# Attention's suffix sums with a split operand in rounded fp32, and scores packed into three PSUM banks

### What does this kernel compute?

```
def stick_breaking(q, k, v):          # in blocks of 128 queries
    ...
    z = jnp.einsum("bhqd,bhkd->bhqk", qb, kb).astype(jnp.float32) * scale
    causal = s_pos[None, :] < t_pos[:, None]
    log_keep = jnp.where(causal, jax.nn.log_sigmoid(-z), 0.0)
    after = lax.cumsum(log_keep, axis=3, reverse=True) - log_keep
    a = jnp.where(causal, jnp.exp(jax.nn.log_sigmoid(z) + after), 0.0)
    outs.append(jnp.einsum("bhqk,bhkd->bhqd", a.astype(vb.dtype), vb))
    ...
```

### What does the change do?

Scores, which took 384 columns of four PSUM banks, now fill three banks of 512: the first 128 keys of two heads in each of banks 0 and 1, the last 128 keys of all heads in bank 2. For the first three groups the suffix operand is split into a rounded high part (a copy on ScalarE) and a remainder (a subtraction on VectorE), and the sums are ten fp32r products in place of eight fp32 ones; the 0/-1 weights are rounded once, in the first group. The last group keeps an unsplit fp32 operand in the new packing. Mask and shift become two instructions each.

```diff
@@ -124,7 +124,9 @@
 
         ring = sb("ring", [P, SLOTS, 2048])
         resid = sb("resid", [P, NT, D])
+        CONST = nc.sbuf_base
         const = sb("const", [P, C_END])
+        suffix_r = nc.alloc_sbuf_tensor_at("suffix_r", [P, 2, P], F32R, offset=CONST + 4 * C_NSUF)
         vecs = sb("vecs", [P, V_END])
         ffn_gain = sb("ffn_gain", [P, 2, KD])
         bias = sb("bias", [P, 2, 20])
...
@@ -181,8 +183,10 @@
         qT = at(76 * KB, "qT", [P, HG, SEQ])
         vrow = at(80 * KB, "vrow", [P, NT, HG * HD])
         raw = at(84 * KB, "raw", [P, NT, HG, HD])
-        lnk = at(88 * KB, "lnk", [P, HG, ZC])
-        soft = at(94 * KB, "soft", [P, HG, ZC])
+        lnk = at(88 * KB, "lnk", [P, 3, 4 * P])
+        soft = at(94 * KB, "soft", [P, 3, 4 * P])
+        soft_hi = at(88 * KB, "soft_hi", [P, 3, 4 * P], F32R)
+        soft_lo = at(94 * KB, "soft_lo", [P, 3, 4 * P], F32R)
         att = soft
         squares = at(100 * KB, "squares", [P, HG, HD])
         junk_att = at(88 * KB, "junk_att", [P, D])
...
@@ -432,6 +439,22 @@
         def last_y_ps(c, h):
 
             return ps[CAP * h:CAP * h + CAP, 1, 0:HALF] if c % 2 == 0 else ps[CAP * h:CAP * h + CAP, 0, HALF:2 * HALF]
+
+        def first_keys(z, h):
+
+            return z[:, h // 2, (h % 2) * SEQ:(h % 2) * SEQ + SEQ]
+
+        def last_keys(z, h):
+
+            return z[:, 2, h * P:h * P + P]
+
+        def all_first_keys(z):
+
+            return z[:, 0:2, :].rearrange("p b (h c) -> p (b h) c", h=2)
+
+        def all_last_keys(z):
+
+            return z[:, 2, :].rearrange("p (h c) -> p h c", h=HG)
 
         def in_tiles(s, t, c):
 
...
@@ -903,7 +926,7 @@
             def exp_terms(g):
 
                 act.wait_ge(z_done, g + 1)
-                nc.scalar.activation(lnk[:, :, :], ps[:, 0:HG, 0:ZC], ACT.Abs).then_inc(act_step, 1)
+                nc.scalar.activation(lnk[:, :, :], ps[:, 0:3, :], ACT.Abs).then_inc(act_step, 1)
                 act.wait_ge(act_step, 2 * g + 1)
                 nc.scalar.activation(lnk[:, :, :], lnk[:, :, :], ACT.Exp, scale=-1.0).then_inc(act_step, 1)
 
...
@@ -912,8 +935,13 @@
                 act.wait_ge(act_step, 2 * g + 2)
                 nc.scalar.activation(lnk[:, :, :], lnk[:, :, :], ACT.Ln, bias=1.0).then_inc(ln_done, 1)
 
+            def rounded(g):
+
+                act.wait_ge(soft_done, 3 * g + 3)
+                nc.scalar.activation(soft_hi[:, :, :], soft[:, :, :], ACT.Copy).then_inc(soft_hi_done, 1)
+
             def weights(g):
-                act.wait_ge(shift_done, g + 1)
+                act.wait_ge(shift_done, 2 * g + 2)
                 nc.scalar.activation(att[:, :, :], lnk[:, :, :], ACT.Exp).then_inc(att_done, 1)
 
             def square_rows(t):
...
@@ -940,7 +968,13 @@
                 units(4, 5)
                 if first:
                     square_rows(1)
-                units(6, 7, 8, 9)
+                    act.wait_ge(late_loaded, 16)
+                    nc.scalar.activation(suffix_r[:, :, :], const[:, C_NSUF:C_NSUF + 2 * P].rearrange("p (a c) -> p a c", a=2),
+                                         ACT.Copy).then_inc(suffix_done, 1)
+                units(6)
+                if not first:
+                    rounded(G - 1)
+                units(7, 8, 9)
                 if first:
                     act.wait_ge(rs_done, 3)
                 projected(G, 0)
...
@@ -1477,23 +1511,32 @@
             def softplus(g):
 
                 dve.wait_ge(ln_done, g + 1)
-                nc.vector.scalar_tensor_tensor(out=soft[:, :, :], in0=ps[:, 0:HG, 0:ZC], scalar=0.0, in1=lnk[:, :, :],
+                nc.vector.scalar_tensor_tensor(out=soft[:, :, :], in0=ps[:, 0:3, :], scalar=0.0, in1=lnk[:, :, :],
                                                op0=ALU.max, op1=ALU.add).then_inc(soft_done, 1)
 
             def masked(g):
 
                 dve.wait_ge(late_loaded, 16)
-                dve.wait_ge(soft_done, 2 * g + 1)
-                nc.vector.scalar_tensor_tensor(out=soft[:, :, :],
-                                               in0=const[:, C_ADD:C_ADD + ZC].unsqueeze(1).to_broadcast([P, HG, ZC]),
-                                               scalar=0.0, in1=soft[:, :, :], op0=ALU.is_ge,
-                                               op1=ALU.mult).then_inc(soft_done, 1)
+                dve.wait_ge(soft_done, 3 * g + 1)
+                seen = const[:, C_ADD:C_ADD + P].unsqueeze(1).to_broadcast([P, HG, P])
+                for part in (all_first_keys(soft)[:, :, 0:P], all_last_keys(soft)):
+                    nc.vector.scalar_tensor_tensor(out=part, in0=seen, scalar=0.0, in1=part, op0=ALU.is_ge,
+                                                   op1=ALU.mult).then_inc(soft_done, 1)
+
+            def remainder(g):
+
+                dve.wait_ge(soft_hi_done, g + 1)
+                nc.vector.tensor_tensor(soft_lo[:, :, :], soft[:, :, :], soft_hi[:, :, :].bitcast(F32),
+                                        ALU.subtract).then_inc(soft_lo_done, 1)
 
             def shift(g):
 
                 dve.wait_ge(cum_done, g + 1)
-                nc.vector.tensor_tensor(lnk[:, :, :], ps[:, 0:HG, 0:ZC],
-                                        const[:, C_ADD:C_ADD + ZC].unsqueeze(1).to_broadcast([P, HG, ZC]),
+                nc.vector.tensor_tensor(all_first_keys(lnk), all_first_keys(ps),
+                                        const[:, C_ADD:C_ADD + SEQ].unsqueeze(1).to_broadcast([P, HG, SEQ]),
+                                        ALU.add).then_inc(shift_done, 1)
+                nc.vector.tensor_tensor(all_last_keys(lnk), all_last_keys(ps),
+                                        const[:, C_ADD:C_ADD + P].unsqueeze(1).to_broadcast([P, HG, P]),
                                         ALU.add).then_inc(shift_done, 1)
 
             def outputs(g):
...
@@ -1517,7 +1560,10 @@
                     mean_square(2, True)
                 else:
                     masked(G - 1)
-                units(6, 7, 8, 9)
+                units(6, 7)
+                if not first:
+                    remainder(G - 1)
+                units(8, 9)
                 head_squares(G, 0)
                 units(10)
                 head_scale(G, 0)
...
@@ -2116,29 +2162,37 @@
             def scores(g):
                 pe.wait_ge(heads_out, 4 * g + 4)
                 for h in range(HG):
-                    mm(ps[:, h, 0:SEQ], kT[:, h, 0:P], qT[:, h, :], start=True, stop=False, skip_group_check=True)
-                    last = mm(ps[:, h, SEQ:ZC], kT[:, h, P:SEQ], qT[:, h, P:SEQ], start=False, stop=True,
+                    mm(first_keys(ps, h), kT[:, h, 0:P], qT[:, h, :], start=(h % 2 == 0), stop=False, skip_group_check=True)
+                    last = mm(last_keys(ps, h), kT[:, h, P:SEQ], qT[:, h, P:SEQ], start=(h == 0), stop=False,
                               skip_group_check=True)
                 last.then_inc(z_done, 1)
 
-            def suffix_sums(g):
-
-                pe.wait_ge(late_loaded, 16)
-                pe.wait_ge(soft_done, 2 * g + 2)
-                for h in range(HG):
-                    mm(ps[:, h, 0:ZC], const[:, C_NSUF:C_NSUF + P], soft[:, h, :], start=False, stop=False,
-                       skip_group_check=True)
-                    last = mm(ps[:, h, P:SEQ], const[:, C_NONE:C_NONE + P], soft[:, h, SEQ:ZC], start=False, stop=True,
-                              skip_group_check=True)
+            def suffix_sums(g, split=True):
+
+                if split:
+                    pe.wait_ge(suffix_done, 1)
+                    pe.wait_ge(soft_lo_done, g + 1)
+                else:
+                    pe.wait_ge(soft_done, 3 * g + 3)
+                parts_of = (soft_hi, soft_lo) if split else (soft,)
+                weights_of = suffix_r if split else suffix_r[:, :, :].bitcast(F32)
+                for bank in range(3):
+                    for part in parts_of:
+                        mm(ps[:, bank, :], weights_of[:, 0, :], part[:, bank, :], start=False, stop=False, skip_group_check=True)
+                for bank in range(2):
+                    for part in parts_of:
+                        last = mm(ps[:, bank, :].rearrange("p (h c) -> p h c", h=2)[:, :, P:SEQ], weights_of[:, 1, :],
+                                  part[:, 2, bank * SEQ:bank * SEQ + SEQ], start=False, stop=part is parts_of[-1],
+                                  skip_group_check=True)
                 last.then_inc(cum_done, 1)
 
             def mix_values(g):
                 pe.wait_ge(att_done, g + 1)
                 for h in range(HG):
                     c = (h % 2) * SEQ
-                    mm(ps[:, 6 + h // 2, c:c + SEQ], vrow[:, 0, h * P:(h + 1) * P], att[:, h, 0:SEQ], start=True,
+                    mm(ps[:, 6 + h // 2, c:c + SEQ], vrow[:, 0, h * P:(h + 1) * P], first_keys(att, h), start=True,
                        stop=False)
-                    last = mm(ps[:, 6 + h // 2, c + P:c + SEQ], vrow[:, 1, h * P:(h + 1) * P], att[:, h, SEQ:ZC],
```

(10 more changed lines are left out.)

### What does the profiler show before the change?

The page is one execution under the profiler, slowest core; times in us unless marked ns, Lnnn a source line. Parts: engine busy times, 40 slices in busy tenths (PEclk is TensorE's granted clock), DMA queues, the critical chain, the costliest instruction groups (busy, mean ns, idle before and its releaser), DMA issues.

```text
span 1380.7 us, 21741 instructions
## 1 busy us (share of the span) xinstructions
PE 1336.4 (97%) x9081; PEld 761.2 (55%) x9081; DVE 557.0 (40%) x906; ACT 412.3 (30%) x636; POOL 45.6 (3%) x37
## 2 busy tenths in 40 slices
PE   9899999998999999999999999999999999899998
PEld 8544444443344458888888887764434444334443
DVE  5813223232222246666665665561323223122223
ACT  5611111110111136665656575541111111011112
POOL 2200000000000000000000000110000000000000
PEclk9999999999999999999999999999999999999999
DMA  9999999999999999654535545579999999999997
GB/s 358 420 412 421 420 420 421 425 427 428 428 426 425 421 393 374 196 165 160 182 125 189 173 152 183 182 279 376 420 421 420 422 425 426 429 428 427 424 421 287
DMA packets 86223, 480.86 MB, mean 348 GB/s; under 512 B 6402, under 2 KB 6612, under 8 KB 46972
## 3 DMA queue, kind: packets, MB, share of 16 engines
q1 hardware_dynamic: 85708, 476.98, 86.1%
q10 hardware_dynamic: 432, 2.65, 0.5%
HBM read 477.51 MB, written 2.10 MB: 347 GB/s over the span
## 4 chain that ended last, share of the span: by engine, by line
issue 53%; PE 35%; DMA 7%; DVE 2%; POOL 1%; ACT 1%; SPq 1%; POOLq 0%; DVEq 0%; ACTq 0%
PE ps L1833 12%; PE ps L1641 8%; DMA ring<-in_moe_w_up 6%; PE ps L1871 5%; PE ps L1722 2%; PE ps L1887 2%; PE ps L1798 1%; PE ps L1799 1%; POOL head_rs L669 1%; DMA bias_row<-in_moe_b_rt 1%; PE ps L1926 1%; PE ps L1860 0%; DVE ws L1068 0%; PE ps L1662 0%; PE ps L1939 0%
## 5 line engine op out<-in xcount | busy, mean ns | idle before, releaser
L1833 PE MATMUL ps<-ring,xg 128*64 128x512 f32 x1536 | 361.1, 600 | 24.6 <-DMA ring<-in_moe_w_up 19.4
L1641 PE MATMUL ps<-ws,xs 128*128 128x512 f32 x1632 | 382.2, 392 | 2.5 <-DVE ws L1071 1.1
L1641 PEld LDWEIGHTS ps<-ws,xs 128*128 128x128 f32 x1632 | 302.9, 188 | 70.4 <-DVE ws L1071 3.6
L1833 PEld LDWEIGHTS ps<-ring,xg 128*64 128x64 f32 x1536 | 115.1, 138 | 238.0 <-issue 237.7
L1871 PE MATMUL ps<-ring,hidT 128*64 128x512 f32 x800 | 177.3, 595 | 0.0
L1071 DVE SCALAR_TENSOR_TENSOR ws<-ring,vecs,ws 128x512 fp32r<-128x512 f32 x192 | 134.3, 747 | 87.5 <-ACT ws L690 87.5
L1265 DVE TENSOR_TENSOR y_lo<-ps,y_hi 64x512 fp32r<-64x512 f32 x112 | 77.1, 689 | 191.6 <-ACT y_hi L754 188.9
L690 ACT ACTIVATE ws<-ring,vecs 128x512 fp32r<-128x512 f32 x192 | 127.3, 716 | 83.2 <-PE ps L1641 83.1
L745 ACT ACTIVATE silu_g<-ps,slot_scale 64x512 f32<-64x512 f32 x28 | 19.1, 683 | 401.1 <-PE ps L1833 401.1
L1245 DVE TENSOR_TENSOR resid<-resid,ps 128x512 f32<-128x512 f32 x112 | 72.0, 684 | 165.0 <-PE ps L1799 165.0
L754 ACT ACTIVATE y_hi<-ps 64x512 fp32r<-64x512 f32 x112 | 66.2, 591 | 209.2 <-PE ps L1871 207.2
(11 more groups left out here) (201 smaller groups left out, 865.0 us busy)
## 6 DMA issues: line engine op xcount, KB each, us to landing
ring<-in_moe_w_down SPq DMA_DIRECT2D x68, 1024.0 KB, 16.6
ring<-in_moe_w_gate SPq DMA_DIRECT2D x64, 1024.0 KB, 15.9
ring<-in_moe_w_up SPq DMA_DIRECT2D x64, 1024.0 KB, 16.4
ring<-in_moe_w_gate SPq DMA_DIRECT2D x24, 2048.0 KB, 16.4
ring<-in_moe_w_up SPq DMA_DIRECT2D x24, 2048.0 KB, 20.6
ring<-in_moe_w_down SPq DMA_DIRECT2D x24, 2048.0 KB, 19.3
ring<-in_w_kv SPq DMA_DIRECT2D x32, 1024.0 KB, 5.4
ring<-in_w_q SPq DMA_DIRECT2D x16, 1024.0 KB, 5.2
```

Source lines behind the costliest of these rows:

```text
L1641: last = mm(ps[:, bank + t, :], xs[:, px, k, cols], ws[:, b, pw, j, :], start=(first and j == 0 and n == 0), stop=(last_unit and j == 1 an ...
L1833: last = mm(ps[CAP * h:CAP * h + CAP, b, :], xg[:, b, k, :], both[h][:, j, :], start=(k == 0), stop=(k == KD - 1))
```

### How fast was the old version?

| | |
|---|---|
| time before, median of 3 | 1383.72 us (1380.75 to 1383.76) |
| profiled execution | 1382.63 us, span 1380.7 us |
| PE busy | 1336.4 us, 97% |
| DVE busy | 557.0 us, 40% |
| ACT busy | 412.3 us, 30% |
| granted TensorE clock, mean | 0.996 of full |
| high parts of a slice, ACT L690 | 716 ns each, two for a slice |
| low parts of a slice, DVE L1071 | 747 ns each, two for a slice |

### What was predicted before the run?

TensorE was taken to bound the attention groups. Three groups gaining 1.55 us each gave 4.65 us, with 0.2 us of loss allowed in the last group: 1379.3 us, a gain of 4.4 us or 0.32%, range 1377.0 to 1382.5.

### Did it help?

The kernel now needs 0.57% more time.

| | before | after |
|---|---|---|
| time, median of 5 runs | 1382.22 us | 1392.29 us |
| lowest and highest | 1380.75 to 1383.76 | 1388.58 to 1392.94 |
| profiled span | 1380.7 us | 1390.6 us |
| granted TensorE clock, mean | 0.996 | 0.992 |

The change makes the kernel slower: ratio 1.0057, 95% interval 1.0044 to 1.0071, about 10 us. A gain of 4.4 us had been forecast.

What follows compares the result with a forecast made beforehand.

Steps and rivals of the forecast that it cites:

- what is added runs elsewhere: In three attention groups, a rounding pass on ScalarE (1.49 us) and a subtraction on VectorE (about 1.75 us), off TensorE.
- TensorE is the limit in the attention groups: In the attention stretch TensorE is busy for 76.60 of 77 us, while the DMA share is 0.50.
- The block of sums: A group's suffix sums on TensorE shrink from 3.39 to 1.84 us: six products at 0.230 us, four at 0.115.
- The two margins: Slice 7's low parts come 1.1 us before TensorE needs them, the remainder 2.1 us before the sums start.
- The rival that the prediction named: TensorE pays the 3.24 us added on ScalarE and VectorE in each of three groups: +5.1 us, 1388.8 us; slower 0.05.
- The gain of the groups: The shorter block of suffix sums gains 1.55 us per attention group, 4.65 us for three.
- whatever shortens TensorE's sequence as gained in full: In the attention groups, what shortens TensorE's own sequence shortens the kernel; the stage behind shifts as a whole.

### Why was the prediction wrong?

**The cause.** The kernel got 10 us slower because the one-time rounding of the 0/-1 weights, a copy of 0.42 us on ScalarE, was put ahead of the high parts of slices 6 to 8 of the first group and waits there for a table that lands only 12.4 us after its DMA was issued. ScalarE stood for 9.54 us, TensorE ran out of slices and idled for 8.61 us, and the 72 products behind that took 2.7 us longer, beginning with the granted clock at 0.50, 1.2 GHz: 11.6 us in all in that stretch, with 0.3 at the edge of the gap. Shown from both sides: with the copy moved behind slices 10 and 11, all else as changed, the kernel took 1380.47 us against 1383.59 before (ratio 0.9976); with that copy and wait alone in the kernel before, it took 1396.39 us (ratio 1.0097).

**The step that failed.** The prediction said that what is added runs elsewhere, and listed a rounding pass and a subtraction for each of three groups. The copy of the weights, and the wait in front of it, stood in the diff and got no term in the sum. In the kernel before, VectorE and TensorE wait for the same table only when the first mask and the first sums come, at 598.3 us and later, some 60 us after it lands, so that wait cost nothing and no row showed it. The change brought the first wait for the table forward to 530.8 us, which was not read off the order of the work.

**What was right.** TensorE is the limit in the attention groups, but for one place that the next paragraph tells. The block of sums was forecast at 1.84 us and measured 1.84 (3.39 before). The two margins that were worked out held: the low parts of slice 7 were done 1.6 us ahead of their products (1.1 forecast), the remainder 2.7 us ahead of the sums that read it (2.1 forecast). The rival that the prediction named, that the added 3.24 us on ScalarE and VectorE are paid by TensorE in each group, is not what happened; the time came out on the side that it named, by another road.

**What was a size off.** The gain of the groups was forecast at 4.65 us and is 3.5 by the traces (230.4 us from the first softplus to the last before, 226.9 after), about 1.2 per group in place of 1.55. The forecast took whatever shortens TensorE's sequence as gained in full. The 1.15 us that are missing lie at slice 12, behind the transposes that follow slice 11. Of the second group, the kernel before and then the changed one, with VectorE's low parts of slices 12 and 13, two passes each:

```profile
698.81 2.74 DVE L1071 SCALAR_TENSOR_TENSOR ws<-ring,vecs,ws 128x512 fp32r<-128x512 f32 x4 [2.78 <-ACT ws L690]
699.54 1.03 PE L2113 MATMUL ps<-const,raw 128*128 128x128 f32 x8
700.34 11.15 PE L1641 MATMUL ps<-ws,xs 128*128 128x512 f32 x48
```

```profile
710.30 2.74 DVE L1105 SCALAR_TENSOR_TENSOR ws<-ring,vecs,ws 128x512 fp32r<-128x512 f32 x4 [2.78 <-ACT ws L713]
710.49 1.03 PE L2159 MATMUL ps<-const,raw 128*128 128x128 f32 x8
711.77 11.17 PE L1687 MATMUL ps<-ws,xs 128*128 128x512 f32 x48 [0.25 <-DVE ws L1105]
```

Before, slice 12 was ready at about 700.2, 0.1 us before TensorE took it; after, TensorE is there first and waits until about 711.7. From the transposes to slice 12 it took 0.80, 0.80 and 0.79 us in the three groups before and takes 1.28, 1.28 and 1.17 us after, 1.34 us more in all, a little more than what is missing. With the copy moved and the split kept it is 1.27, 1.27 and 1.16 us, with the split taken out as well 0.79, 0.80 and 0.81. So the lateness comes with the split; no run made slice 12 earlier. With the split taken out and the copy in its harmless place the kernel took 1383.01 us, the time of before (ratio 0.9999): the packing is worth nothing by itself, the split about 3 us. With the copy moved and the split kept the gain was 0.24%, where 0.32% had been forecast.

**What stays open.** In the changed kernel's trace 2.0 us are lost before 524 us, and the clock of one 20 us window (60 to 80 us) is 0.91 there, at 1.00 before. Three later kernels are the same as the changed one up to that place. With the copy moved, the trace comes there 0.5 us later than before; with the idle time filled 0.7 us, with the same window at 0.91; with the split taken out 1.9 us, with the window from 20 to 40 us at 0.91, and that kernel took the time of before in the median. So some 1.5 of the 2.0 us differ from one execution to another; whether the rest belongs to the change was not settled. Nor was the share of the clock tested by itself: filling the idle time with 136 products that no one reads left the time at 1392.85 us, since in that execution the table landed later against ScalarE's arrival and TensorE idled for 3.66 us all the same.

### What carries over to other kernels?

A one-time preparation belongs into the count of what a change adds, with the wait in front of it: look up when its data land and what stands behind it on its engine. On an engine that feeds the limiting one in order, a copy of 0.42 us cost 11.6 us, because TensorE had work for 4.1 us more when ScalarE stopped (530.8 to 534.9 us) and the wait was 9.54; 12 us later in the same order it cost nothing that shows. A wait that is free where it stands is not free where it is moved to.

### What did the runs show of the hardware?

The table's transfer, 320 KB, took 12.3 to 12.8 us from issue to landing in all the traces, with the weights' transfers of 1024 KB ahead of it and the DMA share at 1.05; the transfers of the k and v weights, 1024 KB each, most of them in the attention stage at half the load (DMA share 0.51 from 657 to 734 us), took 5.4 us in the median. A small transfer wasn't a quick one.

ScalarE let nothing pass the waiting copy: the six passes of slices 6 to 8 ran in one piece of 3.77 us once it was done. The Trainium skill, on the page "Perfetto Trace Analysis", section "Tensor Engine Instruction (MATMUL, LD_WEIGHTS)", calls the execution queues of ScalarE and VectorE strict FIFO; this trace agrees for ScalarE, with the 9.54 us in which it ran nothing of slices 6 to 8; VectorE's 11.01 us of waiting came of the high parts that it reads, so they show nothing of its queue.

After 8.61 us of idle time TensorE's granted clock was 0.50 and it made 11 products of 512 columns in 4 us, where the kernel before made 20 from 544 to 548 us; near 550 us it was back at 1.00. The Trainium skill, on the page "TensorE: Matmul & The Clock Gate", section "What's actually happening", says that the gate follows how busy the array has lately been; the trace agrees, with 0.50 behind the gap.

In the kernel with unsplit sums, three fp32 products of 512 columns (six records) ran from 686.97 to 689.54 us, 0.86 us each; in the changed kernel an fp32r one takes 0.23 us from start to start, and one of 256 columns 0.12: half the columns did take half the time, also with a PSUM output in two strips.
